# The masks of the top-k sums multiplied in by the scalar-tensor instruction

## The diff under test

```diff
                 elif k == "AE":
 ...
                     x = eX[e_buf(s)][:].rearrange("p e (a n) -> p (e a) n", a=4)
                     dve.wait_ge("ex", V("ex", s))
                     dve.wait_ge(f"ml{b}", V(f"ml{b}", ("ML", i)))
-                    tt(x, x, mt_of(i)[:, j, :].unsqueeze(1).to_broadcast([128, 8, 128]), ALU.mult).then_inc(sems["em"], 1)
+                    stt(x, x, 1.0, mt_of(i)[:, j, :].unsqueeze(1).to_broadcast([128, 8, 128]), ALU.mult, ALU.mult).then_inc(sems["em"], 1)
```

## What the kernel has to compute

```python
iscore = jnp.where(causal[None], iscore, NEG_INF)
_, sel = lax.top_k(iscore, top_k)          # top_k = 256
ks = gather(k, sel)
vs = gather(v, sel)
s = jnp.einsum('bqhd,bqkd->bqhk', qb, ks).astype(f32) * scale
valid = (sel <= qpos[None, :, None])[:, :, None, :]
pr = jax.nn.softmax(jnp.where(valid, s, NEG_INF), axis=-1)
return jnp.einsum('bqhk,bqkd->bqhd', pr.astype(vs.dtype), vs)
```

## Baseline

| what | value |
|---|---|
| time, median of 3 runs | 3528.58 us (3523.06 to 3528.66) |
| time of the profiled execution | 3523.81 us |
| span of its slowest core | 3522.3 us (all cores 3501.5 to 3522.3) |
| TensorE matmul busy | 3017.3 us, 86% of the span |
| VectorE busy | 1637.3 us, 46% |
| ScalarE busy | 1404.1 us, 40% |
| GpSimd busy | 836.7 us, 24% |
| mask products `eX<-eX,mT` | 136, 136.6 us, mean 1019 ns |
| additions `stg<-t,t` on GpSimd | 136, 215.5 us, mean 1605 ns |

### Profiler output for the unedited kernel

One profiled execution on the slowest core, in us unless ns is written; L12 is line 12 of the kernel. 1 busy time (PEld: TensorE's weight loads), 2 busy tenths in 40 slices (PEclk: granted clock), 3 DMA queues, 4 the chain that ended last, 5 costly groups with the idle time before them and its releaser, 6 DMA issues.

```text
span 3522.3 us, 39872 instructions; the slowest of 8 cores (3501.5 to 3522.3 us)
## 1 busy us (share of the span) xinstructions
PE 3017.3 (86%) x14920; PEld 1292.5 (37%) x15216; DVE 1637.3 (46%) x2431; ACT 1404.1 (40%) x1874; POOL 836.7 (24%) x968
## 2 busy tenths in 40 slices
PE   7996589887999889888777899889976799888997
PEld 2442233332333333333222344434432344443443
DVE  2214378446788778612357522552114313555114
ACT  2111246543466555556554423642110214653113
POOL 0013323124411241101124300340015201233014
PEclk9998799998999999999999999989988899999998
DMA  7457423347433225331353453615466643556432
GB/s 134 72 93 174 98 52 63 76 100 213 95 61 67 51 40 95 71 85 36 90 159 91 82 110 75 139 35 99 74 133 167 140 84 82 145 146 124 80 63 75
DMA packets 175951, 341.03 MB, mean 97 GB/s; under 512 B 63888, under 2 KB 101520, under 8 KB 173712
## 3 DMA queue, kind: packets, MB, share of 16 engines
q0 software_dynamic: 55456, 190.41, 32.0%
q1 hardware_dynamic: 120304, 148.06, 13.4%
HBM read 465.88 MB, written 62.91 MB: 150 GB/s over the span
## 4 chain that ended last, share of the span: by engine, by line
PE 58%; DVE 15%; DMA 9%; ACT 8%; issue 5%; POOL 3%; SPq 2%; ACTq 0%; POOLq 0%; DVEq 0%; another core or an unknown queue 0%
PE pp L1075 58%; DVE hn L1472 4%; ACT eX L1320 3%; DVE I L1472 2%; DVE mk L1477 2%; POOL stg L1743 2%; SPq L1812 2%; DVE eX L1469 2%; DMA fm_s<-stg 2%; DMA vs<-vos 1%; DMA hs<-h 1%; DVE t L1469 1%; DVE act L1469 1%; DMA qk_s<-stg 1%; ACT eO L1320 1%
## 5 line engine op out<-in xcount | busy, mean ns | idle before, releaser
L1075 PE MATMUL pp<-hn,w 128*128 128x512 bf16 x7076 | 1660.1, 389 | 142.5 <-DVE t L1469 55.0
L1075 PEld LDWEIGHTS pp<-hn,w 128*128 128x128 bf16 x7232 | 702.8, 100 | 1044.4 <-issue 183.2
L1075 PE MATMUL pp<-act,w 128*128 128x512 bf16 x2710 | 645.3, 384 | 22.1 <-issue 10.7
L1469 DVE TENSOR_TENSOR act<-sg,pp 128x512 bf16<-128x512 f32 x352 | 240.2, 685 | 697.1 <-PE pp L1075 647.9
L1320 ACT ACTIVATE sg<-pp 128x512 f32<-128x512 f32 x416 | 247.3, 596 | 776.9 <-PE pp L1075 755.6
L1320 ACT ACTIVATE eX<-pp 128x1024 bf16<-128x1024 f32 (+3 forms) x296 | 282.1, 953 | 316.5 <-PE pp L1075 315.3
L1075 PEld LDWEIGHTS pp<-act,w 128*128 128x128 bf16 x2816 | 257.5, 98 | 329.8 <-issue 53.6
L1320 ACT ACTIVATE sq<-h 128x1024 bf16<-128x1024 f32 x144 | 151.2, 1055 | 488.0 <-DVE h L1472 236.6
L1743 POOL TENSOR_TENSOR stg<-t,t 128x512 bf16<-128x512 f32 x136 | 215.5, 1605 | 305.0 <-DVE t L1469 177.3
L1472 DVE SCALAR_TENSOR_TENSOR hn<-h,gsb,rstd 128x512 bf16<-128x512 f32 x256 | 186.0, 796 | 112.8 <-ACT rstd L1320 112.8
L1469 DVE TENSOR_TENSOR t<-pp,rope 128x1024 f32<-128x1024 f32 x136 | 159.8, 1217 | 124.3 <-POOL stg L1743 102.9
(11 more groups left out here) (109 smaller groups left out, 2334.8 us busy)
## 6 DMA issues: line engine op xcount, KB each, us to landing
w<-ffn_a_wg POOLq DMA_DIRECT2D x44, 512.0 KB, 6.3
w<-ffn_a_wu POOLq DMA_DIRECT2D x44, 512.0 KB, 7.3
w<-ffn_b_wg POOLq DMA_DIRECT2D x44, 512.0 KB, 5.3
w<-ffn_b_wu POOLq DMA_DIRECT2D x44, 512.0 KB, 7.1
w<-ffn_a_wd POOLq DMA_DIRECT2D x32, 512.0 KB, 7.0
hs<-h SPq DMA_DIRECT2D x8, 2048.0 KB, 11.2
h<-hs SPq DMA_DIRECT2D x8, 2048.0 KB, 19.2
w<-ffn_b_wd POOLq DMA_DIRECT2D x32, 512.0 KB, 6.6
```

Source lines behind the costliest of these rows:

```text
L1075: return pe.op(eng.matmul(out, lhsT=lhsT, rhs=rhs, start=start, stop=stop))
L1469: return dve.op(eng.tensor_tensor(out=out, in0=a, in1=b, op=op))
```

## Timing with the edit

New time over old: 1.0094, so slower.

| | before | after |
|---|---|---|
| ratio after / before | | 1.0094, 95% interval 1.007 to 1.0117 |
| fastest and slowest run | 3523.06 to 3538.85 us | 3562.14 to 3568.16 us |
| mask products alone, median, core 2 | 693 ns | 1226 ns |
| from the start of the last product `eX<-eX,mats` to that of the last mask product, median of 8 cores | 252.7 us | 282.8 us |

The change makes the kernel slower by 0.94%, which is 33 us of a time before of about 3530 us. The forecast was 3545 us, with 3565 us as its upper bound: the direction was right and the size was about half of what came. Runs in which the cores of one die were slowed under a lower granted clock are left out of every ratio and time here, and since the profiled execution of after has such cores (4 to 7), both traces are read on core 2, whose mean granted clock was 0.950 before and 0.951 after.

A forecast was written before the change was run, and what follows sets the result against it. The prediction held that no single engine sets the pace in layer 0's top-k sums. It added 8 us for ten periods and 9 us for the other masks, 17 us, giving 3545 us, between 3528 and 3565.

The forecast's parts named there:

- The pace of the new instruction: Layer 0 top-k masks: scalar-tensor product about 1.25 us for 1024 bf16 elements, 0.55 us more where it runs alone.
- Up to half of the hold-up beside GpSimd's adds would go: Four masks beside two adds: with half of the 3.56 us hold-up left, a period's VectorE time is 10.4 us.
- ten periods: Layer 0 top-k sums, 1880 to 1985 us: each period grows 0 to 1.5 us, say 0.8, together 8 us.
- the sum: Total growth of the kernel: 8 us from the ten periods and 9 us from the other 85 masks, 17 us.
- the case with all of the hold-up: Same periods: all of the 3.56 us stays, VectorE needs 12.2 us, 1.5 us more per period.
- A fifth of the growth of the masks outside those ten periods would show: Other 85 masks, in fuller TensorE stretches and under DMA waits: 0.55 us each, 47 us, a fifth visible, 9 us.
- The way to a faster kernel: Ten periods give back 8 us and more, four masks 5.0 us, kernel 3520 us; faster by over 0.2%: chance 0.11.

## Looking back

### Why the prediction was right about the direction and wrong about the size

The main cause of the measured outcome is that the mask product lost its double pace, 0.69 to 1.23 us for 1024 bf16 elements, in a stretch where four of the five masks between two rotary pairs lie on the chain that sets the pace: the first three behind the pair and the last one before the next. Such a period grew from 10.73 to 12.86 us, four times 0.53. When the old tensor-tensor instruction was made to walk its operands in steps of two elements, it took 1.36 us and the kernel 1.0103 of before (interval 1.0048 to 1.0159), with a second stretch of 282.0 us, the same as the change's 282.8. No run shows another fault of the scalar-tensor instruction.

- **The pace of the new instruction: right.** The prediction had 1.25 us from the 773 ns of the same instruction on 512 f32 elements; it measured 1.226. The Trainium skill, in "VectorE: DVE Perf Modes" under "What auto-detection actually checks", says that VectorE takes its mode of two elements per cycle if every tensor is 16-bit with a step of plus or minus one, and that an operation is capped by the modes that firmware enables for it. The run with a step of two agrees with the first part: 0.69 became 1.36 us with the types unchanged. The second part fits the new instruction, which took 1.226 us on the same 16-bit tensors with unit step.
- **Up to half of the hold-up beside GpSimd's adds would go: wrong, and the step that failed.** Four masks beside two adds took 6.32 us, 3.56 more than four alone. The prediction had nothing more per period if half of that went and 1.5 us more if all of it stayed, and took the middle, 0.8 us, 8 us over ten periods; it gave no row for a hold-up that shrinks. All of it stayed: 8.45 - 4 x 1.226 = 3.55 us. Over the whole stretch the hold-ups even rose, from 30 to 40 us on core 2. The period grew by 2.13 us, four times 0.53. From the point at which VectorE had the mask of the last long wait (1857.8 us before, 1859.9 after, core 2) to the last mask there are 11 rotary pairs, and this length was 129.9 us before and 150.4 after: 20.5 us where the sum had 8. A part of the error is arithmetic of another kind: the prediction set VectorE's new busy time against the old period, and took the idle 1.4 us of that period as free for any mask. It lies, all but a little, before the lone mask, and only the fourth mask of the row could grow into it (the gap fell from 1.54 to 1.01 us). This is why even the case with all of the hold-up came out at 1.5 us and not at 2.13.
- **A fifth of the growth of the masks outside those ten periods would show, 9 us: too small.** The early part of the second stretch grew by 130.1 - 124.5 = 5.6 us on core 2 and the first stretch by 6.9 us, 12.5 us together.
- **The way to a faster kernel, that the hold-up belongs to the fast form of the product: wrong.** The hold-up was the same 1.78 us for each add with either form. It comes from what stands beside: with GpSimd's rotary additions of that stretch replaced by fills that read no SBUF, the mean mask took 0.70 and 1.26 us, against 1.01 and 1.65 us with them. The Trainium skill, in "SBUF — State Buffer" under "Who interferes with whom", says that a VectorE instruction with two SBUF inputs contends with a GpSimd instruction that reads SBUF and not with one that only writes; these four means agree.
- **That the slow masks also lengthen GpSimd's adds is not the price.** The adds rose from 2.04 to 2.55 us in the mean. But with the fast product and 0.55 us of unrelated VectorE work ahead of it, the adds took 1.91 us and the stretch still grew, from 252.7 to 286.1 us; a part of that growth is TensorE's, which was busy for 204 us against 190. In the steady period, where all of the growth is four times the mask's own 0.53 us, nothing is left for the longer adds to explain.
- **What the hold-ups do is to put more masks on the chain.** With them the change cost 30.1 us in the second stretch, and four of five masks of a steady period count. With the rotary additions of that stretch replaced by fills it cost 17.1 us, and two of five count. With the slow product at only the first two masks behind each rotary pair, or only at the others, a period grew by 1.06 us instead of 2.13.

All 100 masks of the second stretch grew by 53 us together at their own pace; 30 us was paid. How the early part of the stretch pays its 5.6 us was not followed mask by mask. Nor was TensorE's own share: it was busy for 190 us of the second stretch before and 194 after on core 2, at granted clocks of 0.92 and 0.91, but in the steady period its piece of the chain is 0.95 us in both.

### What to carry to other kernels

In this kernel the double pace in 16 bit with unit steps belonged to the tensor-tensor instruction and not to the scalar-tensor one. An equal result through an instruction with one operation more cost 0.53 us on 0.69, so look for the pace (elements per ns) in the rows before swapping one for another. On an engine that works in order, what counts is not its busy share over a period (here 9.4 of 10.7 us), and idle time just before an instruction does not make its growth free either. The lone mask had 1.5 us of idle time before it and counted in full, because the next rotary pair stands behind it; the free mask was the one just ahead of the gap. Follow the chain of a whole period, from one instruction to the next of its kind, and count the grown instructions on it. A hold-up between two engines should be kept whole in a sum until a row shows that it shrinks.

### What the runs showed of the hardware that was not expected

The hold-up between the masks and GpSimd's adds did not depend on how long the masks were: 3.56 us for two adds with masks of 0.69 us, 3.55 us with masks of 1.23 us, while the adds themselves went from 2.5 to 3.03 us each. In the chains one mask beside an add takes 2.52 us before and 3.05 after; taking off the mask (0.69 and 1.23 us) and an add (1.28 us in the median of before) leaves 0.55 and 0.54 us. That is as if the two engines took turns, one instruction each, with about half a microsecond lost a turn; this is an estimate from these rows and was not tested. And replacing the rotary additions of the second stretch by fills helped the whole kernel little: 0.9957 of before, interval 0.9911 to 1.0003, though the masks took 69 us of VectorE time in the stretch and not 99 to 101, and the stretch got 9.4 us shorter.
